# Retention's query projections of five tiles, made in pieces inside the attentions

### What is the reference?

```python
h = rmsnorm(x, norm_g)
proj = jnp.einsum('btd,de->bte', h, w_in)
rq, rk, rv, rg, aq, ak, av, ag, iq, ik, iw = jnp.split(proj, SPLIT_POINTS, axis=-1)
rq = rope(rq.reshape(b, t, RET_HEADS, RET_HEAD_DIM), pos, RET_HEAD_DIM, RET_ROPE_THETA)
rk = rope(rk...) * (RET_HEAD_DIM ** -0.5)
ro, new_ret = retention(rq, rk, rv, ret_state)          # chunk-recurrent, 4 heads of 128
ro = rmsnorm(ro, ret_gn_g...) * jax.nn.silu(rg)
...
ao = dsa_attend(aq, iq, iw, pos, k, v, ki, kpos, topk)  # indexer, top 256 keys, 8 heads of 64
ao = ao * jax.nn.silu(ag)
mix = jnp.einsum('bte,ed->btd', jnp.concatenate([ro, ao], axis=-1), w_out)
y = rmsnorm(x + mix, final_g)
```

### What was edited?

The query projections of retention's tiles 5, 6, 7 and 8 are made in attentions 3, 4, 5 and 6, where these tiles' turned rows are at hand, and that of tile 0 in attention 7, once its turned rows have been loaded back. Each is cut into six pieces of four matmuls, one behind each of heads 1 to 6 (the sample's into four, behind heads 1 to 4). The bank in which they gather is set aside: in attentions 3 to 7 six banks go round in place of seven. ScalarE copies each finished projection to `stage[0]`, from where it is stored to device memory (`retention_queries`); retention loads it into the free half of `gate` and rotates it from there. The query weights are split two tiles earlier, the cached indexer keys pass through `xin` instead of the staging buffers, and the first late weights are loaded after the last store of queries. In the retention loop of tiles 4 to 7 `k` of the next tile comes first, and `v` is cut in two around the `out` product.

```diff
+AHEAD_RQ = 5
+FIRST_RQ = {1: (0, 4), 2: (4, 8), 3: (8, 12), 4: (12, 16), 5: (16, 20), 6: (20, 24)}
+SAMPLE_RQ = {1: (0, 2), 2: (2, 4), 3: (4, 6), 4: (6, 8)}
...
         elif t + 2 >= TILES:
             order.append(("between", "weights", (t, h)))
+        if AHEAD_RQ <= t + 2 < TILES and h in ahead_parts(t + 2):
+            order.append(("between", "rq", (t + 2, ahead_parts(t + 2)[h])))
+        if t == NT - 1 and h in FIRST_RQ:
+            order.append(("between", "rq0", FIRST_RQ[h]))
...
-            among = NB - 3 if t == SAMPLE else NB - 1
+            among = NB - 3 if t == SAMPLE else NB - 2 if t + 2 >= AHEAD_RQ else NB - 1
...
+                elif step[:2] == ("between", "rq"):
+                    if step[2][1][0] == 0:
+                        take(("rq", "A", step[2][0]), NB - 2)
...
+            def store_ahead(t):
+                wait_drained(sp, ("rq", "A", t))
+                sp.dma_start(rq_mem[t * P:(t + 1) * P, :], stage[0][:]).then_inc(rq_stored, 16)
+            def load_ahead(t):
+                sp.wait_ge(rq_ready, t)
...
+                sp.dma_start(gate[:, BW:D], rq_mem[bass.ds(t * P, P), :]).then_inc(rq_in, 16)
...
-            with sp.Fori(2, TILES) as t:
+            with sp.Fori(2, AHEAD_RQ) as t:
                 load_turned("R", t)
+            with sp.Fori(AHEAD_RQ, SAMPLE) as t:
+                load_ahead(t)
+                load_turned("R", t)
...
+            def project_ahead(t, part):
+                if t == SAMPLE:
+                    product_sample(("rq", "A", t), SLOT["rq"], xT, part=part)
+                else:
+                    project("rq", "rq", "A", t, t == AHEAD_RQ, part)
...
             turn_back(NT - 1)
-            project_r("q", 0, True)
             attend(SAMPLE)
...
+            def retain_tile_ahead(t):
+                retain(t, state, (lambda: project_r("k", t + 1, begins="k"),
+                                  lambda: project_r("v", t + 1, part=(0, PRODUCTS // 2)),
+                                  lambda: project_r("v", t + 1, part=(PRODUCTS // 2, PRODUCTS))))
...
-            with pe.Fori(1, NT - 1) as t:
+            with pe.Fori(1, AHEAD_RQ - 1) as t:
                 retain_tile(t)
-            retain_tile(NT - 1)
+            with pe.Fori(AHEAD_RQ - 1, NT - 1) as t:
+                retain_tile_ahead(t)
+            retain_tile_ahead(NT - 1)
...
+            def copy_ahead(t):
+                key = ("rq", "A", t)
+                wait_filled(act, key)
...
+                act.copy(stage[0][:], of(key)[:]).then_inc(*drains(key))
```

More of the change, by code:

```diff
@@ L95, with ahead_parts @@
 BETWEEN_HEADS = {1: "kv", 5: "turn"}
+AHEAD_RQ = 5
+FIRST_RQ = {1: (0, 4), 2: (4, 8), 3: (8, 12), 4: (12, 16), 5: (16, 20), 6: (20, 24)}
+SAMPLE_RQ = {1: (0, 2), 2: (2, 4), 3: (4, 6), 4: (6, 8)}
+def ahead_parts(t):
+    return SAMPLE_RQ if t == SAMPLE else FIRST_RQ
 CACHED = {(NT - 2, 2): ("ci", 0), (NT - 2, 3): ("ci", 1), (NT - 1, 5): ("ck", 0), (NT - 1, 7): ("ck", 1)}
@@ L170, in copy_order @@
             held.append([step, 3 if step[1] == "turn" and len(groups_of(t)) > 1 else 2])
+            continue
+        if step[:2] == ("between", "rq"):
+            if step[2][1] == list(ahead_parts(step[2][0]).values())[-1]:
+                held.append([step, 1])
             continue
@@ L303, in hybrid_stream_step @@
     xT_mem = nc.dram_tensor("turned_x", (TILES * P, 2 * D), F32).ap()
+    rq_mem = nc.dram_tensor("retention_queries", (TILES * P, BW), F32).ap()
     with ExitStack() as ctx:
@@ L327, in hybrid_stream_step @@
         STAGES = 3
+        where_stage = place[0]
         stage = [sb(f"stage{s}", [P, BW]) for s in range(STAGES)]
@@ L379, in hybrid_stream_step @@
         pT = [sb(f"pT{i}", [P, 4, P]) for i in range(2)]
-        pT += [sb(f"pT{2 + i}", [P, 4, P], at=[where_slots + ((i + 1) * SLOTS - 1) * w_bytes + (KD - 1) * BW * 4])
-               for i in range(2)]
+        pT_stage = [sb(f"pT_stage{i}", [P, 4, P], at=[where_stage + i * BW * 4]) for i in (1, 2)]
+        pT_slot = [sb(f"pT_slot{i}", [P, 4, P], at=[where_slots + (LATE_ROW + i) * BW * 4]) for i in range(2)]
         oT = pT[1][:].rearrange("p j n -> p (j n)")
@@ L390, in turned_places @@
                 return [buf[:, 0:size, :] for buf in pT[0:2]] + wide
-            return [buf[:, size * i:size * (i + 1), :] for buf in pT for i in range(4 // size)]
+            if t == 2:
+                start = keys_of(t + 2) + 16
+                wide = [buf[:, start:start + size * P].rearrange("p (j n) -> p j n", n=P) for buf in (idx, work)]
+                return [buf[:, 0:size, :] for buf in pT] + wide
+            more = [] if t < 2 else pT_slot if t == NT - 1 else pT_stage
+            return [buf[:, size * i:size * (i + 1), :] for buf in pT + more for i in range(4 // size)]
         low = sb("low", [P, AH, 3])
@@ L501, in hybrid_stream_step @@
         fg_in = sem("fg_in")
-        R_BANK = {"q": 5, "k": 6, "v": 2, "kv": 3, "out": 4, "turn_q": 0, "turn_k": 1, "scores": 7}
+        ci_in = sem("ci_in")
+        rq_stored = sem("rq_stored")
+        rq_in = sem("rq_in")
+        q_in_turned = sem("q_in_turned")
+        R_BANK = {"q": 6, "k": 5, "v": 2, "kv": 3, "out": 4, "turn_q": 0, "turn_k": 1, "scores": 7}
         uses = [0] * NB
@@ L514, in take, with take_turned @@
             uses[b] += 1
-        def take_turned(t):
-            take(("turn_iq", "A", t))
-            take(("turn_kv", "A", t))
+        def take_turned(t, among=NB - 1):
+            take(("turn_iq", "A", t), among=among)
+            take(("turn_kv", "A", t), among=among)
         def take_attention(t):
-            among = NB - 3 if t == SAMPLE else NB - 1
+            among = NB - 3 if t == SAMPLE else NB - 2 if t + 2 >= AHEAD_RQ else NB - 1
             for step in attention_order(t):
                 if step[:2] == ("between", "turn"):
-                    take_turned(step[2])
+                    take_turned(step[2], among)
                 elif step[0] == "between" and step[1] in ("ci", "ck"):
@@ L528, in take_attention @@
                         take(key, among=among)
-                elif step[0] == "between" and step[1] not in ("weights", "rk", "angles", "aq"):
-                    take((step[1], "A", step[2]))
+                elif step[:2] == ("between", "rq"):
+                    if step[2][1][0] == 0:
+                        take(("rq", "A", step[2][0]), NB - 2)
+                elif step[0] == "between" and step[1] not in ("weights", "rk", "angles", "aq", "rq0"):
+                    take((step[1], "A", step[2]), among=among)
                 elif step[0] in ("score", "turn"):
@@ L565, in hybrid_stream_step @@
         base_r = list(uses)
-        base_o = [b + TILES for b in base_r]
+        base_o = [b + (AHEAD_RQ if i == R_BANK["q"] else TILES) for i, b in enumerate(base_r)]
         O_BANK = {"rg": 5, "ag": 6, "y1": 2, "turn0": 0, "turn1": 1, "y0": 7, "ys0": 5, "ys1": 6}
@@ L703, in slot_items @@
             return [(slot, what, k) for k in range(KD)]
-        items = (slot_items(0, "iq") + slot_items(1, "kv") + slot_items(2, "aq") + slot_items(3, "rq")[:KD - 1]
-                 + [(None, "ci", b) for b in range(2)]
-                 + slot_items(0, "rk")[:LATE_ROW] + slot_items(2, "rv")[:2] + slot_items(3, "rq")[KD - 1:]
+        items = (slot_items(0, "iq") + slot_items(1, "kv") + slot_items(2, "aq") + slot_items(3, "rq")
+                 + slot_items(0, "rk")[:LATE_ROW] + slot_items(2, "rv")[:2]
                  + slot_items(0, "rk")[LATE_ROW:] + slot_items(2, "rv")[2:] + slot_items(1, "rg")
@@ L728, in staged_at @@
             if i >= N_EARLY or i % EARLY == 0:
-                count[s.name] = count.get(s.name, 0) + 16 * (len(COLS[w]) if slot is not None else 2)
+                count[s.name] = count.get(s.name, 0) + 16 * len(COLS[w])
             return s, count[s.name]
@@ L734, in hybrid_stream_step @@
         for slot, w, k in items:
-            if slot is not None:
-                n += 1
-                split_no[w, k] = n
+            n += 1
+            split_no[w, k] = n
         slot_free = {"rk": ("iq", "A", SAMPLE), "rv": ("aq", "A", SAMPLE), "rg": ("attended", SAMPLE),
-                     "ag": ("q", "R", SAMPLE), "wo0": ("k", "R", SAMPLE), "wo1": ("v", "R", SAMPLE)}
+                     "ag": ("q", "R", AHEAD_RQ - 1), "wo0": ("k", "R", SAMPLE), "wo1": ("v", "R", SAMPLE)}
         SLOT = {w: slot for slot, w, _ in items}
@@ L743, in hybrid_stream_step @@
         first_late = item_no["rk", 0]
-        late = [item[1:] for item in items[first_late:item_no["rg", 0]] if item[1] != "rq"]
+        late = [item[1:] for item in items[first_late:item_no["rg", 0]]]
         late_at, n = {}, 0
@@ L760, in load, with load_cached_indexer @@
                 if i >= N_EARLY + STAGES:
[L761 to L773, removed]
+                    sp.wait_ge(w_split, split_no[items[i - STAGES][1:]])
+                rows = wo_rows if w.startswith("wo") else w_rows
+                for src, dst, n in COLS[w]:
```

(113 more changed lines are left out.)

19 lines of the change are left out of this document (7 added, 12 removed).

### What did one profiled run look like?

The page is one execution under the profiler, slowest core; times in us unless marked ns, Lnnn a source line. Parts: engine busy times, 40 slices in busy tenths (PEclk is TensorE's granted clock), DMA queues, the critical chain, the costliest instruction groups (busy, mean ns, idle before and its releaser), DMA issues.

```text
span 825.7 us, 12408 instructions
## 1 busy us (share of the span) xinstructions
PE 743.5 (90%) x4200; PEld 608.5 (74%) x4200; DVE 485.5 (59%) x1188; ACT 337.5 (41%) x768; POOL 166.7 (20%) x361
## 2 busy tenths in 40 slices
PE   5899988889989797876899999999999999999993
PEld 4687857677778686755778778888787788888872
DVE  6543687979797888889765323323565533323244
ACT  6655565757576684666462111101245210101110
POOL 1332314131302222010112121112240111100111
PEclk9998999999999999999999999999999999999997
DMA  9620030411202021033356111222565532233431
GB/s 282 226 84 23 27 115 17 130 46 46 79 14 77 10 77 31 15 89 77 116 163 191 47 48 67 70 70 70 179 223 195 187 91 101 88 110 119 127 102 38
DMA packets 36863, 79.80 MB, mean 97 GB/s; under 512 B 13712, under 2 KB 14880, under 8 KB 35536
## 3 DMA queue, kind: packets, MB, share of 16 engines
q1 hardware_dynamic: 29968, 59.81, 23.3%
q0 software_dynamic: 6416, 19.31, 7.4%
q10 hardware_dynamic: 432, 0.09, 0.1%
HBM read 58.67 MB, written 20.53 MB: 96 GB/s over the span
## 4 chain that ended last, share of the span: by engine, by line
PE 55%; DVE 20%; ACT 7%; DMA 7%; issue 6%; POOL 2%; DVEq 0%; SPq 0%; ACTq 0%; POOLq 0%
PE bank L943 40%; DMA xT<-turned_x 4%; DVE probs L1838 3%; DVE work L1683 3%; PE bank L962 3%; PE bank L975 2%; DVE w_lo L1577 2%; PE bank L1114 2%; PE bank L1127 2%; DMA stage<-in_w_out 1%; DVE idx L1664 1%; ACT w_hi L1265 1%; PE bank L1047 1%; PE bank L1048 1%; PE bank L1190 1%
## 5 line engine op out<-in xcount | busy, mean ns | idle before, releaser
L943 PE MATMUL bank<-w_hi,xT 128*128 128x512 f32 (+1 forms) x1040 | 335.2, 391 | 7.3 <-DVE xT L1610 2.8
L943 PEld LDWEIGHTS bank<-w_hi,xT 128*128 128x128 f32 x1040 | 193.9, 189 | 50.6 <-DMA xT<-turned_x 6.4
L943 PE MATMUL bank<-w_lo,xT 128*128 128x512 f32 (+1 forms) x520 | 200.2, 385 | 0.0
L943 PEld LDWEIGHTS bank<-w_lo,xT 128*128 128x128 f32 x520 | 98.6, 190 | 17.2
L943 PE MATMUL bank<-w_hi,mT 128*128 128x512 f32 x256 | 82.8, 397 | 1.2 <-DVE w_lo L1577 0.9
L1114 PE MATMUL bank<-ident,probs 128*128 128x128 f32 (+1 forms) x284 | 44.4, 285 | 32.2 <-ACT probs L1364 29.8
L1364 ACT ACTIVATE probs<-probs,low 128x128 f32<-128x128 f32 (+7 forms) x60 | 47.7, 799 | 49.4 <-DVE low L1838 49.4
L1114 PEld LDWEIGHTS bank<-ident,probs 128*128 128x128 f32 (+1 forms) x284 | 31.8, 142 | 44.2 <-ACT probs L1364 37.2
L1374 ACT COPY pT<-bank 128x384 f32<-128x384 f32 (+3 forms) x100 | 44.6, 483 | 43.9 <-PE bank L1114 43.3
L943 PEld LDWEIGHTS bank<-w_hi,mT 128*128 128x128 f32 x256 | 48.1, 188 | 13.8 <-DVE w_lo L1577 2.5
L1423 ACT ACTIVATE bank<-bank 128x384 f32<-128x384 f32 (+5 forms) x108 | 48.4, 476 | 23.1 <-PE bank L1048 22.5
(11 more groups left out here) (241 smaller groups left out, 1275.0 us busy)
## 6 DMA issues: line engine op xcount, KB each, us to landing
xT<-turned_x SPq DMA_DIRECT2D x34, 512.0 KB, 4.3
stage<-in_w_in SPq DMA_DIRECT2D x40, 256.0 KB, 2.8
turned_x<-xT SPq DMA_DIRECT2D x9, 1024.0 KB, 5.7
xin<-in_x_prompt SPq DMA_DIRECT2D x16, 256.0 KB, 4.1
y_row<-in_x_prompt SPq DMA_DIRECT2D x16, 256.0 KB, 5.3
stage<-in_w_out SPq DMA_DIRECT2D x16, 256.0 KB, 3.0
out<-y_row POOLq DMA_DIRECT2D x16, 256.0 KB, 2.4
early<-in_w_in SPq DMA_DIRECT2D x3, 1024.0 KB, 7.0
```

The costliest lines, as they stand in the source:

```text
L943: mm = pe.matmul(out, (lo if which == 2 else hi)[:, k, :], (w_lo if which == 1 else w_hi)[slot][:, k, 0:width], start=(i == 0), stop=(i == ...
```

### What were the times without the change?

| what | before |
|---|---|
| median of 3 runs | 825.0 us (823.36 to 827.78) |
| the profiled execution | 827.29 us, span 825.7 us, mean granted clock 0.983 |
| TensorE (PE) busy | 743.5 us, 90% |
| TensorE weight loads (PEld) | 608.5 us, 74% |
| VectorE (DVE) busy | 485.5 us, 59% |
| ScalarE (ACT) busy | 337.5 us, 41% |
| GpSimd (POOL) busy | 166.7 us, 20% |
| share of the ending chain | PE 55%, DVE 20%, ACT 7%, DMA 7%, issue 6% |

### What did the forecast say?

TensorE was taken to limit retention, TensorE and VectorE to alternate in attentions 3 to 7. Gains of 17.5 + 3 less 12 us of growth give 8.5 us, plus 2 to 3 for the clock: 814 us, range 803 to 823.

### Did it help?

The edit saved 1.2% of the run time.

The kernel takes 815.02 us (814.83 to 816.7, 4 runs) against 825.24 us before (823.36 to 827.78, 4 runs): ratio 0.9879, 95% interval 0.9849 to 0.9908. The spans of the two profiled executions are 813.3 and 825.7 us, 12.4 us apart; the medians are 10.2 us apart, as the execution profiled before was one of the longer ones (827.29 us). The mean granted clock is 0.976 (0.983 before).

The account below looks back on a forecast made before the run.

Parts of the forecast that it names:

- What the attentions paid: Attentions 3 to 7: taking in the query pieces lengthens them by 3.5, 3.5, 2.5, 1.5 and 1 us, 12 in all.
- a surcharge: Attentions 3 to 7: six banks in rotation for seven and one more copy on ScalarE; no separate size given.
- the first two terms: Attentions 3 and 4: predicted growth of 3.5 us each from the pieces.
- the later ones: Attentions 5, 6 and 7: predicted growths of 2.5, 1.5 and 1 us from the pieces.
- about 4: Attention 4: idle time of about 4 us counted as room for 5.60 us of pieces.
- The strongest way to slower: Attentions: pieces delay transposes, each grows 5.6 us, missing bank adds 1.5 each; 35.5 against 20.5 gained, about 840 us; slower 0.06.
- Tile 0's projection: Between attention 7 and the sample's: 5.60 us of projection leave, partly covering other waits; counted as 3 us gained.
- The turned rows: Retention: longer waits for turned rows, about 0.8 us more in four tiles, 3 us.
- the 17.5 predicted: Retention tiles: 20.5 us of projections leave, less 3 us of longer waits for turned rows, leaving 17.5 us gained.
- The clock: Attentions 5 and 7: filled pauses may keep the granted clock up, 2 to 3 us more gained.
- net of 8.5 us: Whole kernel: 17.5 + 3 - 12 = 8.5 us gained, before the clock's 2 to 3 us.

### Why was the prediction right on the time and wrong on most of its smaller terms?

**The forecast.** It said 814 us within 803 to 823; measured 815.0. It said that TensorE is the limit of the retention tiles, so that projections taken out come off the end, and that part of them comes back as longer attentions. Both hold. The sizes below missed both ways and partly cancelled, so that the total came within 1 us is in part luck.

**The main cause.** Retention's last tiles fell from 82.4 to 61.2 us when 88 matmuls, 20.5 us of TensorE's time, left them, while the four attention stages (each from the start of one tile's index scores to the next) that took them, in pieces of four matmuls, grew by 7.1 us. With one projection put back into retention its tile took 22.2 us in place of 16.1. With the pieces left out of these attentions altogether the four stages were 6.8 us shorter, so two thirds of the moved work cost no time there. TensorE's idle time in the four stages was 23.8 us without the pieces and 14.1 with them: 9.7 us of the moved work stand in it and 6.8 us made the stages longer. Four of the 88 matmuls stand in that kernel too. The rest, some 3 us by which TensorE's other matmuls were busy for less, was not traced. The Trainium skill, Perfetto Trace Analysis, Optimization Strategy, says that where the most-contended engine changes over time, interleaving such regimes may help; the measured 21.2 us out of retention against 7.1 us into the attentions agree.

**What the attentions paid: 12 us predicted, 7.1 measured.** The prediction gave growths of 3.5, 3.5, 2.5, 1.5 and 1 us to attentions 3 to 7, from idle time less piece time and a surcharge. The stages grew by 4.9, 1.3, 0.6 and 0.3 us, and attention 7 by nothing. Of that the pieces measured 3.5, 3.4, -0.1 and 0.1 us; the other split of the first two also shows with the missing bank alone (1.1 us more, then 1.5 us less). So the first two terms fit, and the later ones were mis-sized. The prediction gave attention 6 a whole 5.60 us of pieces, where the sample's are 3.7, by its own figure. In attention 5 it counted pieces and idle time on TensorE alone. But there VectorE led: followed back from the end of that stage without the pieces, the chain of work has 20.6 us of VectorE and 14.0 of TensorE in 51.9 us, and with the pieces 44.1 us of TensorE in the same 51.8. Idle time alone does not tell the stages apart: it was 5.5 us where the pieces cost 3.5 and 3.4 us, and 5.9 where they cost nothing. The "about 4" of attention 4 idle us of attention 4 stands in no row, and 3.2 of the 24.6 us of waits for exponentials lie behind attention 7.

**The strongest way to slower** was that the pieces hold back the transposes and scores and that the missing bank costs 1.5 us an attention. The bank alone, taken away from the kernel before, changed nothing (ratio 0.9996, interval 0.9978 to 1.0014). The delay is real, but most of it is avoided by pieces: with each projection in one lump behind head 1 the kernel took 824.0 us, the four stages were 9.4 us longer than with pieces, and VectorE waited 4.5 us for one head's scores. The Trainium skill, PSUM — Partial Sum Buffer, Engine vs sequencer instructions, says that matmuls start and complete in program order; that wait of VectorE behind 24 matmuls agrees.

**Tile 0's projection: 3 us predicted, 0.1 measured.** The prediction counted a gain for taking 5.6 us of matmuls out between attention 7 and that of the sample. From the start of attention 7 to the first retention tile it takes 83.85 us before and 83.75 after, and 84.37 with the projection put back whole and the pieces taken out of attention 7. The projection had filled a wait for VectorE's rounding of the sample's queries; taken out, it left TensorE 3.8 us idle.

**The turned rows: 3 us of longer waits predicted, none measured.** TensorE's waits for turned rows in retention are 3.5 us before and 2.1 after. The prediction inferred a longer wait from the shorter distance between load and use; neither that nor the parked queries' load shows in the traces.

**The end of retention: not predicted, 3.6 us given back.** The first output tile's stretch grew from 42.0 to 45.6 us. So of the 21.2 us that retention's last tiles gave, the sample's 3.7 among them, 17.6 reached the end, next to the 17.5 predicted. The amount came out, the reason did not: the prediction took its 3 us off for turned rows. From the last landing of retention's turned rows to the start of steady output it takes 61 to 64 us in every kernel tried, with the sample's query projection in it (61.5 us before) or without (62.1 after), so its 3.7 us brought nothing that shows. Why is open. The granted clock of the first output tile's stretch was 0.96, 1.00 before, and 16 matmuls at its start took 3.57 us (597.02 to 600.59) against 2.02, at the lower of the two levels, 1.2 GHz, behind a wait of 2.2 us. These 1.55 us are not shown to be the cause: with three weight rows loaded earlier, the same matmuls took 2.02 us again, a load of 5.06 us left the chain, and steady output still began at 638.9 us (638.5 after).

**The clock: 2 to 3 us hoped for, no net gain seen.** In attention 5's stage it rose from 0.97 to 1.00. That stage had run at the lower level for about 3 us before (276 to 279 us), which at half speed is some 1.5 us of TensorE's work by estimate, and that gain may be part of why its pieces were free. In the next stage it fell from 1.00 to 0.97. In that of attention 7 and the sample it fell from 0.96 to 0.92, and the stretch did not grow. The mean over the span fell from 0.983 to 0.976.

**In sum.** The prediction's net of 8.5 us, and 2 to 3 for the clock, stands beside 12.4 in the traces and 10.2 in the medians. Term by term in the traces: +7.1 for +12, 0 for -3, -21.2 for -17.5, -1.5 in retention tiles that were not changed (the kernel before with six banks alone has 87.5 us there, for 88.6 before and 87.1 after, so most of it is scatter between executions), +3.6 at the end, and -0.4 in what is left.

### What carries over to other kernels?

Work of an engine moves with profit from a stage which that engine paces to one which another paces. Count it fully where it leaves. Where it arrives, idle time is only an upper bound for what is free: look at which engine the chain of that stage runs over, and whether it changes (here 5.5 to 5.9 us idle took the same 5.6 us of pieces for 3.5, 3.4 and 0 us). Cut the work to pieces: in this kernel the same matmuls in one lump held the next head's scores back and cost 9.4 us more. Ask of each moved item whether its old place was on the path; here the one that filled a wait brought nothing.

### What did the runs show of the hardware that was not expected?

- TensorE's granted clock fell in the stretch in which a filler was taken out (0.96 to 0.92 in attention 7 and the sample's): behind a wait of 3.8 us for VectorE it was at the lower level from 407.6 us, when the matmuls began again, to about 416 us, and a score matmul of 384 columns took 0.52 us, 0.34 before. With tile 0's projection back in that place the same matmul took 0.34 us, and the granted clock of the stretch was 0.94. Another stretch at the lower level, in the last heads of attention 7, stands before that place in both kernels (about 388 to 395 us before, 399 to 402 after) and is not the filler's. The length of the whole (83.8 and 84.4 us) did not follow the clock.
- Six PSUM banks in rotation for seven changed no total; they moved 1.1 us into one attention and 1.5 us out of the next.
